# Scale, shift and indexer stages of a hybrid attention and convolution layer: another order of the work

## The edit

The squares of x are added up by DVE between its scale chunks, no longer by POOL. The shift is a product of c with a 1024 x 1024 block in two halves: before, DVE formed a partial sum over four chunks in each half and PE added the other four and the sum over partitions in one row, which ACT copied and PE turned into columns; now DVE takes all eight chunks, and PE sums over the partitions straight into columns. DVE forms half of the second partial sum ahead of the norm of the own input and half after the first half of h. All GLU products come behind the first logits: those of block 0 between the logits of heads 1 to 3, those of block 1 after the last. The low part of the indexer keys is formed after the second half of h. The rounds at which the search takes GLU products, taps and the convolution's sum are others, and the convolution's mean is taken after the first attention score in place of ahead of the last conv-gate product. The steps behind it (variance, swish, pointwise product, and ACT's sign pass) are placed later among the scores.

```diff
@@ -43,18 +43,18 @@
-U_ROUND = {1: 0, 2: 1, 6: 2, 8: 3}
+U_ROUND = {2: 0, 5: 1, 8: 2, 11: 3}
 Q_ROUND = {13: 0, 14: 1}
-CONV_ROUND = 16
+CONV_ROUND = 20
 GC_ROUND = 28
-CONV_FROM = 4
...
-VARIANCE_AFTER, RSTD_AFTER, POINTWISE_AFTER = 0, 2, 10
-SWISH_AFTER = (1, 1, 2, 3)
-BIAS_AFTER = 10
+VARIANCE_AFTER, RSTD_AFTER, POINTWISE_AFTER = 1, 3, 12
+SWISH_AFTER = (4, 4, 5, 6)
+BIAS_AFTER = 12
 GATE_AFTER = (13, 14)
-SIGN_AFTER = 11
+SIGN_AFTER = 15
...
-        SHIFT_DVE = (range(0, 4), range(2, 6))
-        SHIFT_PE = [[k for k in range(KC) if k not in SHIFT_DVE[n]] for n in range(2)]
...
@@ -397,7 +391,7 @@
             sp.wait_ge(s_xp, KC)
             sp.wait_ge(s_sq, KC)
             load(q_w[:], w_q, s_qw)
-            sp.wait_ge(s_srow, 2)
+            sp.wait_ge(s_spart, 2)
             load(gc_w[:], w_gc, s_gcw)
...
-            def shift_row(half):
-
-                sums = [(shift_landed(half, k), 16, c_act[:, k:k + 1], shift_w[:, half, k, :]) for k in SHIFT_PE[half]]
-                sums.insert(4 * half, (s_spart, half + 1, ones[:, 0:1], shift_part[:, half, :]))
-                for n, (ready, count, one, other) in enumerate(sums):
-                    pe.wait_ge(ready, count)
-                    ins = nc.tensor.matmul(psum[0:1, BANK_OWN, :], one, other, start=(n == 0), stop=(n == len(sums) - 1))
-                ins.then_inc(s_srow, 1)
-
             def shift_columns(half):
 
-                pe.wait_ge(s_srs, half + 1)
+                pe.wait_ge(s_spart, half + 1)
                 pe.wait_ge(s_ms, 1)
                 if half == 1:
                     pe.wait_ge(s_shift, 1)
-                for k in range(HC * half, HC * half + HC):
-                    last = nc.tensor.matmul(psum[:, BANK_COL, SHR + k:SHR + k + 1], srow[:, k * P:(k + 1) * P],
-                                            ones[0:1, 0:1], start=True, stop=True)
+                for k in range(HC):
+                    last = nc.tensor.matmul(psum[:, BANK_COL, SHR + HC * half + k:SHR + HC * half + k + 1],
+                                            shift_part[:, half, k * P:(k + 1) * P], ones[:, 0:1], start=True, stop=True)
                 last.then_inc(s_shr, 1)
 
             def key_bias(half):
@@ -536,26 +521,20 @@
                 last = nc.tensor.matmul(psum[:, BANK_COL, SSQ + b:SSQ + b + 1], sqacc[:, b * P:(b + 1) * P],
                                         ones[:, 0:1], start=True, stop=True)
             last.then_inc(s_sums, 1)
-            pe.wait_ge(s_vv, 1)
-            shift_row(0)
+            shift_columns(0)
             last.then_inc(s_kvt, 1)
-            shift_columns(0)
-            pe.wait_ge(s_srs, 1)
-            shift_row(1)
             key_bias(0)
-            pe.wait_ge(s_kk, 1)
-            pe.wait_ge(s_kil, 1)
-            glu_input(0, 0, HC)
+            indexer_queries(0)
             shift_columns(1)
-            indexer_queries(0)
             key_bias(1)
             indexer_queries(1)
             head_weights(0)
-            glu_input(1, 0, HC)
-
+            pe.wait_ge(s_vv, 1)
+            pe.wait_ge(s_kk, 1)
...
                 last.then_inc(s_lg, 1)
                 if n == 0:
                     head_weights(1)
-
-            glu_input(0, HC, KC)
-            glu_input(1, HC, KC)
+                else:
+                    glu_input(0, (0, 0, 3, 6)[n], (0, 3, 6, KC)[n])
+
+            glu_input(1, 0, KC)
...
             for n in range(CC):
-                if n == CC - 1:
-                    conv_mean()
                 own_product(BANK_GC, gc_w, n, s_gcp)
...
                 for k in GA_AFTER.get(n, ()):
                     gate_part = nc.tensor.matmul(psum[:, BANK_GA, :], h[:, k, HALO:EXT], ga_w[:, k, :], start=(k == 0),
                                             stop=(k == KC - 1))
+                if n == 0:
+                    conv_mean()
...
             for half in range(2):
-                act.wait_ge(s_srow, half + 1)
-                nc.scalar.copy(srow[:, halves(half)], psum[0:1, BANK_OWN, :]).then_inc(s_srs, 1)
                 if half == 1:
                     make_diagonals(13, DIAGS_ACT)
...
@@ -1069,42 +1046,51 @@
                 link(V.tensor_scalar(tmp, tmp, -0.5, 1.5, ALU.mult, ALU.add))
                 link(V.tensor_tensor(dst, dst, tmp, ALU.mult))
 
-            def shift_partial(half):
-
-                for k in SHIFT_DVE[half]:
+            def shift_partial(half, first, last):
+
+                for k in range(first, last):
                     dve.wait_ge(shift_landed(half, k), 16)
                     dst, w, c = shift_part[:, half, :], shift_w[:, half, k, :], c_act[:, k:k + 1]
-                    if k == SHIFT_DVE[half][0]:
+                    if k == 0:
                         ins = V.tensor_scalar(dst, w, c, None, ALU.mult)
                     else:
                         ins = V.scalar_tensor_tensor(out=dst, in0=w, scalar=c, in1=dst, op0=ALU.mult, op1=ALU.add)
-                    if k == SHIFT_DVE[half][-1]:
+                    if k == KC - 1:
                         ins.then_inc(s_spart, 1)
                     else:
                         link(ins)
 
+            def add_square(j):
+                dve.wait_ge(s_sq, j + 1)
+                if j >= 2:
+                    dve.wait_ge(s_sqa, j - 1)
+                V.tensor_tensor(sqacc[:], sqacc[:], sq[:, j % 2, :], ALU.add).then_inc(s_sqa, 1)
+
             for j in range(KC):
                 scale_partial(j)
-
+                if j >= 3:
+                    add_square(j - 2)
+
+            scale_column(KC - 1)
+            add_square(KC - 2)
             dve.wait_ge(s_sqo, 1)
             V.tensor_reduce(sqs[:], sqo[:].rearrange("p k t -> p t k"), mybir.AxisListType.X, ALU.add).then_inc(s_sqs, 1)
-            scale_column(KC - 1)
-            dve.wait_ge(s_sq, KC)
-            dve.wait_ge(s_sqa, KC - 2)
-            V.tensor_tensor(sqacc[:], sqacc[:], sq[:, (KC - 1) % 2, :], ALU.add).then_inc(s_sqa, 1)
-            shift_partial(0)
+            add_square(KC - 1)
+            shift_partial(0, 0, KC)
             own_variance()
 
             dve.wait_ge(s_sums, 2)
             V.tensor_scalar(ms, psum[:, BANK_COL, SSQ:SSQ + TB], 1.0 / D, EPS, ALU.mult, ALU.add).then_inc(s_ms, 1)
+            shift_partial(1, 0, HC)
             dve.wait_ge(s_sqrt, 1)
             inverse_root(rx_bc[:], mu_own, own_tmp)
             V.tensor_tensor(xown[:], xown[:], rx_bc[:].rearrange("p (a t) -> p a t", a=1).broadcast_to([P, KC, EXT]),
                             ALU.mult).then_inc(s_xn, 1)
 
             dve.wait_ge(s_xn, 1)
-            shift_partial(1)
-            for half in range(2):
+
+            def own_input(half):
+
                 ks = slice(HC * half, HC * half + HC)
                 dve.wait_ge(s_shr, half + 1)
                 V.tensor_tensor(shift8[:, ks], psum[:, BANK_COL, SHR + HC * half:SHR + HC * half + HC],
@@ -1113,12 +1099,14 @@
                 for k in range(HC * half, HC * half + HC, 2):
                     V.tensor_scalar(h[:, k, :], xown[:, k, :], g1[:, k:k + 1], shift8[:, k:k + 1], ALU.mult, ALU.add)\
                         .then_inc(s_h[0], 1)
-                if half == 0:
-
-                    dve.wait_ge(s_kih, 2)
-                    V.tensor_tensor(ki_lo[0:HD, :], two(BANK_KVT)[0:HD, :], ki_hi[0:HD, :], ALU.subtract).then_inc(s_kil, 1)
-                    dve.wait_ge(s_kil, 1)
-                    V.tensor_copy(ki_lo[HD:P, :], ki_lo[0:HD, :]).then_inc(s_kil, 1)
+
+            own_input(0)
+            shift_partial(1, HC, KC)
+            own_input(1)
+            dve.wait_ge(s_kih, 2)
+            V.tensor_tensor(ki_lo[0:HD, :], two(BANK_KVT)[0:HD, :], ki_hi[0:HD, :], ALU.subtract).then_inc(s_kil, 1)
+            dve.wait_ge(s_kil, 1)
+            V.tensor_copy(ki_lo[HD:P, :], ki_lo[0:HD, :]).then_inc(s_kil, 1)
...
-            for j in range(1, KC - 1):
-
-                pool.wait_ge(s_sq, j + 1)
-                if j >= 2:
-                    pool.wait_ge(s_sqa, j - 1)
-                G.tensor_tensor(sqacc[:], sqacc[:], sq[:, j % 2, :], ALU.add).then_inc(s_sqa, 1)
```

More of the change, by code:

```diff
@@ L44 @@
 GATE_SLOTS = 6
-U_ROUND = {1: 0, 2: 1, 6: 2, 8: 3}
+U_ROUND = {2: 0, 5: 1, 8: 2, 11: 3}
 Q_ROUND = {13: 0, 14: 1}
-CONV_ROUND = 16
+CONV_ROUND = 20
 GC_ROUND = 28
-CONV_FROM = 4
+CONV_FROM = 5
 GA_AFTER = {1: (0,), 3: range(1, 5), 5: (5,), 7: (6,), 13: (7,)}
-VARIANCE_AFTER, RSTD_AFTER, POINTWISE_AFTER = 0, 2, 10
-SWISH_AFTER = (1, 1, 2, 3)
-BIAS_AFTER = 10
+VARIANCE_AFTER, RSTD_AFTER, POINTWISE_AFTER = 1, 3, 12
+SWISH_AFTER = (4, 4, 5, 6)
+BIAS_AFTER = 12
 GATE_AFTER = (13, 14)
-SIGN_AFTER = 11
+SIGN_AFTER = 15
 COLS, _n = {}, 0
@@ L170, in hybrid_block @@
         shp = new("shp", [P, T])
-        srow = at("srow", place[0] - 4 * K, [1, T])
         q = new("q", [P, NH, P], F32R)
@@ L238, in hybrid_block @@
         s_xn = sem("own_normed")
-        s_srow = sem("shift_row_done")
-        s_srs = sem("shift_row_ready")
         s_shr = sem("shift_columns_done")
@@ L864, in gate_product @@
```

(4 more changed lines are left out.)

## The program it belongs to

```python
mod = silu(c) @ w_ada + b_ada
shift, scale, gate = split(mod, 3)
h = rmsnorm(x, g_pre) * (1 + scale) + shift
q, k, v, g_att, q_i, k_i, w_i, u_glu, g_conv = split(h @ w_in, SPLIT_POINTS)
# indexer: 4 heads of 64; the 256 best admissible keys of each query
iscore = einsum('th,bths->ts', w_i, relu(einsum('thd,sd->ths', q_i, k_i)))
sel = top_k(where(causal, iscore, -1e30), 256)
# 8 heads of 64 with one shared key/value head, softmax over the selected keys
y_att = softmax(q . k[sel] / 8 - slope * distance) @ v[sel] * silu(g_att)
a, g = split(u_glu, 2)
y = causal_depthwise_conv(a * sigmoid(g), w_dw, width 31) + b_dw
y_conv = (silu(layernorm(y, g_n, b_n)) @ w_pw2 + b_pw2) * silu(g_conv)
out = x + gate * rmsnorm(concat(y_att, y_conv) @ w_out, g_post)
```

## Where the time went without the edit

| | before |
|---|---|
| time, median of 3 runs | 225.03 us (220.34 to 227.49) |
| the profiled execution: span of its slowest core | 224.6 us |
| spans of its eight cores | 214.8 to 224.6 us |
| mean granted TensorE clock, cores 0, 1, 4, 5 | 0.910 to 0.926 |
| the same, cores 2, 3, 6, 7 | 0.817 to 0.827 |
| busy, share of the span | PE 81%, DVE 75%, ACT 45%, POOL 41% |
| the chain that ended last | DVE 49%, PE 38%, DMA 5%, issue 3% |

### Profiler output for the unedited kernel

How to read it: one execution, slowest core, us unless ns; L and a number is a source line. 1 busy time by engine, 2 the same in 40 slices (tenths; PEclk the granted TensorE clock), 3 DMA queues, 4 the chain that set the end, 5 groups by cost and what they waited for, 6 DMA issues and landing times.

```text
span 224.6 us, 2877 instructions; the slowest of 8 cores (214.8 to 224.6 us)
## 1 busy us (share of the span) xinstructions
PE 182.5 (81%) x978; PEld 152.1 (68%) x978; DVE 167.7 (75%) x348; ACT 102.0 (45%) x212; POOL 91.0 (41%) x94
## 2 busy tenths in 40 slices
PE   0379886999999999999999308999997039999980
PEld 0378776944399999999999308857842037998740
DVE  1737999797320289999999999999999968684114
ACT  2033244685710375782998003397207345663120
POOL 0004664420947008876898003499221900900001
PEclk9999999988855788888888755788888657889999
DMA  7999999999999509700180798000000069000002
GB/s 162 276 333 325 328 339 327 314 326 339 331 339 336 190 3 274 287 3 1 50 326 0 233 266 335 7 1 3 0 1 0 0 219 330 15 0 0 3 0 93
DMA packets 7070, 37.70 MB, mean 168 GB/s; under 512 B 784, under 2 KB 912, under 8 KB 5264
## 3 DMA queue, kind: packets, MB, share of 16 engines
q1 hardware_dynamic: 7056, 37.52, 50.7%
HBM read 36.99 MB, written 0.52 MB: 167 GB/s over the span
## 4 chain that ended last, share of the span: by engine, by line
DVE 49%; PE 38%; DMA 5%; issue 3%; SPq 2%; ACT 1%; DVEq 0%; POOLq 0%; POOL 0%; ACTq 0%
DVE tie L1229 17%; DVE parts L1052 7%; PE psum L730 7%; DVE yc L1171 6%; DMA scale_w<-w_scale 5%; PE psum L463 5%; PE psum L528 5%; PE psum L715 4%; DVE small L1264 4%; PE psum L493 3%; PE psum L751 3%; PE psum L441 2%; DVE parts L1049 2%; DVE small L1262 2%; SPq L375 2%
## 5 line engine op out<-in xcount | busy, mean ns | idle before, releaser
L441 PE MATMUL psum<-kvp,xt 128*128 128x192 f32 x128 | 25.2, 357 | 1.6 <-DMA xt<-x_t 1.6
L1361 POOL TENSOR_TENSOR sqacc<-sqacc,sq 128x1024 f32<-128x1024 f32 x6 | 14.3, 2389 | 26.3 <-ACT sq L796 26.3
L441 PEld LDWEIGHTS psum<-kvp,xt 128*128 128x128 f32 x128 | 23.2, 209 | 1.7 <-issue 1.7
L1416 POOL TENSOR_TENSOR yp<-yp,prod 128x256 f32<-128x256 f32 x30 | 21.9, 730 | 3.6 <-ACT prod L857 1.3
L1052 DVE SCALAR_TENSOR_TENSOR parts<-scale_w,small,parts 128x128 f32<-128x128 f32 x48 | 22.2, 516 | 0.0
L857 ACT ACTIVATE prod<-u,colt 128x128 f32<-128x128 f32 x60 | 18.6, 389 | 7.5 <-DVE u L1180 7.0
L1395 POOL TENSOR_TENSOR gate_bc<-gate_bc,gate_w 128x1024 f32<-128x1024 f32 x7 | 17.8, 2540 | 9.4 <-ACT gate_w L866 9.0
L528 PE MATMUL psum<-h,ag_w 128*128 128x158 f32 x128 | 21.5, 338 | 0.0
L528 PEld LDWEIGHTS psum<-h,ag_w 128*128 128x128 f32 x128 | 20.9, 222 | 0.1
L1229 DVE TENSOR_SCALAR_CACHE_REDUCE tie<-lower,small 128x1024 f16<-128x1024 uint16 x16 | 20.5, 1278 | 0.5
L1229 DVE TENSOR_SCALAR_CACHE_REDUCE tie<-upper,small 128x1024 f16<-128x1024 bf16 x15 | 19.1, 1272 | 0.2
(11 more groups left out here) (204 smaller groups left out, 408.7 us busy)
## 6 DMA issues: line engine op xcount, KB each, us to landing
scale_w<-w_scale SPq DMA_DIRECT2D x8, 512.0 KB, 13.8
xt<-x_t SPq DMA_DIRECT2D x8, 512.0 KB, 17.5
ag_w<-w_ag SPq DMA_DIRECT2D x4, 1024.0 KB, 22.0
gate_w<-w_gate SPq DMA_DIRECT2D x8, 512.0 KB, 5.8
wo<-w_out SPq DMA_DIRECT2D x2, 2048.0 KB, 11.7
shift_w<-w_shift SPq DMA_DIRECT2D x3, 1024.0 KB, 23.0
q_w<-w_q SPq DMA_DIRECT2D x1, 2048.0 KB, 28.9
gc_w<-w_gc SPq DMA_DIRECT2D x1, 2048.0 KB, 19.2
```

Of the source, the lines that this page charges most:

```text
L441: last = nc.tensor.matmul(psum[:, b // 2, (b % 2) * KV:(b % 2 + 1) * KV], xt[:, j, b * P:(b + 1) * P], kvp[:, j % 2, :], start=(j == 0 and ...
L1361: G.tensor_tensor(sqacc[:], sqacc[:], sq[:, j % 2, :], ALU.add).then_inc(s_sqa, 1)
L1416: add = G.tensor_tensor(yp[:, cs, :], yp[:, cs, :], part, ALU.add)
```

## Expected

VectorE's threshold search, which waits for the indexer's logits, sets the end: logits 7.4 us earlier, GLU gives back about 2, search starts 5.5 earlier, tail may cost 0 to 2; 5 us net, 220.0 us, range 214.5 to 225.5 us.

## Timing with the edit

Run time went up by 1.8%.

| | before | changed |
|---|---|---|
| time, median of 21 runs | 225.88 us (220.34 to 227.49) | 226.05 us (224.07 to 228.31) |
| ratio of changed to before, 95% interval | | 1.018 (1.012 to 1.024) |
| spans of the eight cores, profiled execution | 214.8 to 224.6 us, mean 219.6 | 218.2 to 224.3 us, mean 221.4 |
| first count of the search, by core | 75.6 to 84.9 us, mean 79.7 | 79.3 to 84.5 us, mean 82.4 |
| busy: PE, DVE, POOL | 81%, 75%, 41% | 75%, 76%, 34% |

In a later set of runs the changed kernel took 225.79 us (221.95 to 226.63, 4 runs) where the kernel before took 222.12 (219.88 to 224.91, 7 runs); no ratio was formed there. The ratio leaves out executions that a lower clock on some cores made longer, which is why it differs from the quotient of the medians, and of the later set's four runs of the changed kernel only the one of 221.95 us would have counted.

A forecast was written before the change was run, and what follows sets the result against it.

The forecast's parts named there:

- The scale ends about 3 us earlier, as DVE is no longer held up beside POOL, and the first shift half gives it back: Head: a scale chunk costs some 3.4 us in place of 4.2; four more shift products leave mean squares near 47 us.
- h's halves at 55.5 and 62 us: Head, ahead of the queries: h's first half estimated at 55.5 us and its second at 62.
- First logits at 68.3 against 75.67 us, 7.4 us earlier: Indexer's logits: PE loses both row products (5.39 us in the first half) and GLU half-blocks; DVE pays some 2.8 us.
- GLU matmuls between the heads give back about 2 us, so the search starts 5.5 us earlier: Among the logits: GLU matmuls between heads take about 2 us off the 7.4 us, so the threshold search starts 5.5 earlier.
- The search then meets no new wait: Threshold search: needs GLU's first product only in round 2, so the 7.79 us block behind the logits has time to finish.
- The pointwise product slips from 155.89 to about 158 us: Late: convolution's sum comes four rounds later, near its old time or 2 to 3 us after; pointwise product slips to 158.
- The tail may cost 0 to 2 us: Kernel's end: with the pointwise product later and ACT's sign pass behind all scores, a cost of 0 to 2 us.
- a tail that becomes the bound: Kernel's end: sign pass 7 us late loses the gain, low clock adds, 227 us; chance of slower 0.09.

## Looking back

### Why the prediction was wrong

The main cause of the measured outcome: the change took PE's work out of the stretch from 44 to 56 us, and TensorE's granted clock fell from 1.00 or 0.81 to 0.50 on every core and mostly stayed there until 74 to 79 us. The first count of the search, expected 5.5 us earlier, came 2.7 us later in the mean of the eight cores (82.4 against 79.7 us). With 13 extra matmuls whose products nobody reads, put where PE had stood idle, the kernel took 219.50 us, 1.1% under the kernel before on that chip (interval 2.5% under to 0.2% over) where the changed kernel is 1.8% over it (1.2 to 2.4%). In mean span over all cores and runs that is 214.0 against 219.2 us, on two chips where the kernel before has 216.4 and 217.2 us. Idle time is not the whole of it: with the extra matmuls the clock of core 0 averaged 0.62 from 44 to 48 us though PE was busy throughout, as it did without them with PE idle, but it was at 0.81 again from 48 us and not at 0.50. So it is shown that the extra matmuls bring the clock back, and not that the gap alone makes it fall.

- "The scale ends about 3 us earlier, as DVE is no longer held up beside POOL, and the first shift half gives it back": right. The scale's last product ended at 35.9 us in place of 38.8; before, four of the 48 products had taken 2.44 us each, the time of one of POOL's additions, and the others 0.34. The mean squares came at 48.0 in place of 47.2 (core 0 of the changed kernel, core 6 of the one before). What was not asked is what PE does meanwhile. It finished the square sums at 43.9 us and stood idle for 4.36 us.
- "h's halves at 55.5 and 62 us": right, 55.2 and 62.4 us on core 0.
- "First logits at 68.3 against 75.67 us, 7.4 us earlier": this step failed on the mean core. The first number was near (66.7 to 72.0 us on the eight cores); the second was the wrong one to set against it. It is core 6's, which ran 64 to 68 us at 0.50 and did gain 7.2 us (bias product ahead of the logits at 68.35 in place of 75.50 us). The cores at 1.00 issued their first logits at 67.4 to 68.8 us before the change. For them nothing was won: PE's chain had fewer instructions, each up to twice as long (the query matmuls of one half of h 3.76 us against 2.05 at 1.00). On the mean of the eight cores the first logits came 2.1 us earlier (69.0 in place of 71.1 us).
- "GLU matmuls between the heads give back about 2 us, so the search starts 5.5 us earlier": this is the main step that failed. It priced the logits and the GLU matmuls among them at the clock of the kernel before. The logits took 5.4 us at 1.00 and 6.1 at 0.81 before; in the changed kernel, 10.0 to 11.5 us, 5.2 us more on the mean core where 2 were allowed for. With all of GLU's products put behind the logits these still took 8.5 to 9.7 us; with PE kept busy they took 6.9 us with GLU among them. They took the same 6.9 us without extra matmuls on three cores of a kernel with only the head changed, whose clock had come back by itself, and 9.9 to 11.4 us on its other five. So GLU costs 1.5 us at a full clock, and the size of 2 us was fair at the clock it assumed. From the last logit to the first count 0.4 us was won, so the sum is 2.1 earlier, 5.2 later and 0.4 earlier: 2.7 us later.
- How much of the 5.5 us there was to win: with the clock kept up by the extra matmuls the first count came at 74.2 us on the mean core, against 76.9 us on the same chip with the head as before and only the search changed. That is 2.7 us; the times were 219.50 and 221.40 us. The rest of the forecast came from its base: core 6 issued its first logits 4.8 us behind the mean core.
- Which gap does it: with only the 4 us gap filled, the clock was 0.73 to 1.00 from 48 to 52 us on the eight cores and fell to 0.50 at the next gap (PE busy 2.09 of 4 us while it waits for DVE's norm), and the kernel took 225.22 us. Filling the first gap alone gains nothing.
- "The search then meets no new wait": right. From first to last count it took 81.6 us on the mean core, 2.9 less than before (84.5). The convolution's taps between the counts took 610 ns each in place of 686 on the slowest core of each; that POOL disturbs them less is argued only. With only the search's rounds and the steps among the scores changed the kernel took 221.40 us against 222.03 before; with only the head changed (squares, shift, GLU's place), 224.78.
- "The pointwise product slips from 155.89 to about 158 us": the second number was near, 159.3 us on the mean core, and the first again was core 6's; on the mean core it slipped by 10.3 us, from 149.0.
- "The tail may cost 0 to 2 us": right, 2.0 us on the mean core: from last count to first row max 12.3 in place of 11.3 us, from there to the end 45.2 in place of 44.2. The prediction named 227 us for a tail that becomes the bound, if the sign pass comes 7 us late and the low clock adds to it. The measured 226.05 us lies near that by luck: the clock took its share in the head, and DVE waited for ACT's signs on two of the eight cores only, for 2.9 and 3.0 us. In the changed kernel, core 3 of the profiled execution, DVE's timeline:

```profile
164.79 2.80 DVE L1260 TENSOR_SCALAR tie<-xs,small 128x1024 f16<-128x1024 f32 x1
167.63 2.29 DVE L1261 TENSOR_TENSOR_SCAN run<-tie 128x1024 f16<-128x1024 f16 x1
172.85 0.21 DVE L1263 TENSOR_SCALAR small<-run,small 128x1 f32<-128x1 f16 x1 [2.93 <-ACT shp L944]
```

The sum by stages, means of eight cores in the profiled executions: first count +2.7, search -2.9, mask +1.0, softmax to end +1.0, together +1.8 us, as the mean span did. Most of the loss is the head's, all the same, as the changed search brings its own cost in the mask with it: over all cores and runs the mean span was 219.2 us with only the head changed and 215.6 us with only the search changed, against 216.4 us before on that chip.

The Trainium skill, page "TensorE: Matmul & The Clock Gate", Part 1, describes a gate that sets the array's clock to 1.2 or 2.4 GHz by how busy the engine has been; this case's trace agrees in part, 1.00 with PE busy throughout (core 0 before) and 0.50 after the gaps (core 0 of the changed kernel), but core 6 before was granted 0.50 from 64 to 72 us with PE listed as busy for 4.00 of each 4 us. The same part of this page of the Trainium skill has a limiter that takes a whole die to 13/16 of the clock. The trace shows that level (0.81), but in the kernel before on cores 2 and 3 from 60 to 80 us while cores 0 and 1 of the same die were at 1.00; here the measurement decides.

What stays open: why the clock fell where PE was busy, as on core 6 before; what share the level of 0.81 has in the differences between sets of runs (the kernel before took 225.9 us in its first set of runs and 222.0 and 222.1 us in later sets on two chips), and whether the tail's 1.0 us, 47.3 us on three cores against 44 on five, is wholly a second fall of the clock. Those three had a clock of 0.51 to 0.55 somewhere from 190 to 200 us. The kernel with 13 extra matmuls had the same on one core, its slowest (0.50 from 190 to 195 us, 47.4 us to the end), and so had the one with only the head changed (0.50, 46.7 us), so neither the clock in the head nor the new order among the scores makes it alone; no kernel kept PE busy there.

### What to carry to other kernels

Work that looks spare on an engine can be what keeps its clock up: before taking it off a chain, look at the windows of that engine for what is left between the waits, and price the chain behind at the clock that the gaps will give. Take the base of a forecast from every core, not from the slowest core's page alone. If dependent work must wait, put other matmuls into the gaps, useful ones if their inputs are ready (here GLU's need h, whose first half came at 55.2 us, behind both gaps), and look at every gap: with the later ones left open the whole gain was gone.

### What the runs showed of the hardware

- A low clock can outlast the idle time. On core 0 of the changed kernel PE was busy for 15.8 of the 16 us from 56 to 72 us and was granted 0.50 all that time.
- A fall needs no idle time in the profile. Core 6 of the kernel before went from 0.81 to 0.50 with PE busy for 4.00 of 4 us from 60 to 64 and from 64 to 68 us; core 0 of the kernel with 13 extra matmuls averaged 0.62 from 44 to 48 us with PE busy for 4.00 us.
- With seven extra matmuls in the first gap, core 0 was granted 0.81 from 48 to 52 us with PE busy for 4.00 us, 0.71 on average from 52 to 56 us with PE busy for 2.09 us, and 0.50 from 56 to 68 us.
- DVE beside POOL, on the slowest core: of the 48 products of 128x128 in the kernel before, 44 took 0.34 us and four, which ran beside POOL's additions of 2.4 us, took 2.44 us each; without these additions all 48 took 0.34 us. The means, 516 and 344 ns, do not show that a single product became as long as one of POOL's additions while its neighbours kept their time.
